# Eight places for the sample steps' values, chunk scores on half the array's rows, state updates into a compact state

## The chip, the cores and the metric

The kernel runs on 1 core of a Trainium2 chip. The metric is the device time of one execution in microseconds; a kernel's time is the median of its runs. The core's engines run side by side, each through its own list of instructions: TensorE (PE, with its weight loads as PEld), VectorE (DVE), ScalarE (ACT), GpSimd (POOL), and SyncE (SP), which here issues the transfers by DMA. They meet at semaphores.

## The reference, cut to what matters

One step of a decoder with two layers, for 512 prompt tokens and 64 sample tokens (8 sequences of 8). Each layer adds a token mixing, a cross attention over 256 memory rows and a gated feed-forward. The change touches the mixing: three groups of heads (6 retention, 6 GLA, 4 mLSTM) run over the prompt in chunks of 128 tokens with a state per head, and over the samples with 8 states of their own. For retention:

```python
def step(S, inp):
    qc, kc, vc = inp
    s = jnp.einsum('bhid,bhjd->bhij', qc, kc) * decay
    o = jnp.einsum('bhij,bhjv->bhiv', s, vc) + jnp.einsum('bhid,bhdv->bhiv', qc, S) * q_decay
    S = S * chunk_decay + jnp.einsum('bhjd,bhjv->bhdv', kc * k_decay, vc)
    return S, o
```

GLA has a decay per key feature (32 per head), mLSTM a normaliser beside the state (a 65th column). Afterwards the heads' outputs are normalised, gated and multiplied by `w_out`. The final states are outputs too.

## The kernel before

A layer runs, in this order: the input projection (`w_in`, units of 512 KB of weights), the value projection (`w_v`, units 0 to 7), the mixing steps, the output projection (`w_out`), cross attention, feed-forward. The large products are split: ScalarE rounds a unit's weights into WH (`upper`), GpSimd makes the rest WL, and PE multiplies the high and low parts; PE waits for WL. Units go through a few slots, so a unit is loaded and split while the ones ahead of it are multiplied.

The mixing has 15 steps, `STEPS`: chunk 0 to 3 and then the samples (chunk 4), each for the groups 0 (3 pairs of heads), 1 (3 pairs) and 2 (2 pairs). Two heads of a pair lie on the partitions 0 to 63 and 64 to 127. Step s consists, on PE, of `scores(s)` and `keys(s)` (transposes of the keys), `back(s - 3)` (transposes of finished outputs) and `outputs(s - 1)`, which multiplies scores by values and queries by state, and then keys by values for the state's update; between them stand parts of the memory projections, so that PE has work while VectorE and ScalarE do the step's rest. The order of each engine is written out by hand.

`scores` of a prompt step multiplies K of a pair (128 rows, two heads) with QE: the queries of the two heads spread apart, with zeros in the other head's half, twice as wide. ScalarE makes QE in `queries_apart`, two copies per step, one step ahead. GLA's scores go by 32 tokens, each with its own keys KG. The state ST of a pair is kept as a block-diagonal matrix of 128 by 128 (130); the update multiplies all 128 key columns of a pair by all 128 value columns, so VectorE's `update_state` takes three operations: PSUM times a half mask, state times decay, sum.

In the sample steps 12 to 14, `own_outputs` multiplies by eight states at once and updates them by KTT and VB, a pair's values spread over the eight sequences (256 KB). VB comes from the DRAM tensor `own_values` (`diag` in the code), which is zeroed once at the start (2 MB from ZERO) and gets the values of each layer written on its diagonal. VB has three places: pairs 0 to 2 are loaded during the prompt steps, pairs 3 to 5 and 6, 7 after the products that free the places. SyncE issues these loads in line with other transfers, among them the memory values' store from VOUT, the prompt states' stores (`p_st`), the reload of the residual XT, the sample states' stores and the `w_out` units, and waits ahead of each for what it needs:

```python
sp.wait_ge(vout_stored.sem, vout_stored.at(l, 16))
sp.wait_ge(st_done.sem, st_done.at(l, 3 * NC))
```

Semaphores used below: `mb_done` counts the steps whose update products are through PE, `st_done` the steps whose state VectorE has updated, `oc_ready` outputs taken from PSUM, `mem_used` parts of the memory projections, `pre_sub` GLA chunks' prepared decays, `sc_stored` the sample states' stores. ScalarE waits for all three of these stores ahead of the weights of the norm behind the mixing. Lines: L636 the helper of PE's matmuls, L850 and L926 its transposes, L1157 ScalarE's helper, L1130 GpSimd's part of the split, L1586 the gate in the input projection, L1942 to L1953 the update of a prompt state, L1959 to L1979 of the sample states, L472 the loads of VB, L507 the zeroing.

## Time and profile before

| | |
|---|---|
| median of 3 runs | 2069.11 us (2066.54 to 2072.26) |
| profiled execution | 2069.55 us |
| its span | 2067.4 us |
| PE busy | 1978.1 us, 96% of the span |
| DVE, ACT, POOL busy | 891.9, 594.6, 649.6 us |
| mean granted clock of PE | 0.974 |

The span is what the profile covers, from the first to the last instruction; 2.15 us lie outside it. In a timeline a row is a run of like instructions on one engine, with its start, its length, its source line, what it writes and reads (`out<-in`), the tile of the array for matmuls (`128*128` is the whole array), the shape of the moving operand, and the number of instructions.
### The profile page before, as it was taken

Reading aid. Unit: us, or ns where it says so; the run is one execution under the profiler, and the core shown is the slowest. Engines: PE = TensorE matmul, PEld = TensorE weight load, DVE = VectorE, ACT = ScalarE, POOL = GpSimd, SP = SyncE. Lnnn points to the kernel's source line nnn. Section 1 sums busy time; section 2 is a strip of 40 time slices with the busy share of each in tenths; the row PEclk is TensorE's granted clock in tenths of the full one; section 3 lists DMA queues with packets and bytes.
Section 4 is the critical chain, followed back from the end, with each engine's and each line's share of the span. In section 5 each row is a group of like instructions: output and inputs, shape, how many; then the busy total and the mean of one; then the engine's idle time right before and its main releaser. Section 6 shows DMA issues by size and latency. Waiting matters only on the chain.

```text
span 2067.4 us, 32603 instructions
## 1 busy us (share of the span) xinstructions
PE 1978.1 (96%) x14294; PEld 1833.1 (89%) x14294; DVE 891.9 (43%) x1270; ACT 594.6 (29%) x835; POOL 649.6 (31%) x311
## 2 busy tenths in 40 slices
PE   7999999899999999999999999998989999999996
PEld 7997786698699999999999978758977999999996
DVE  5537677443343320332336477763442533113324
ACT  4113622232342221222321255212332422212221
POOL 3333012242034334333433320123411433343332
PEclk9999899799999999999999998979999999999998
DMA  5432222545222222222244222245261222222221
GB/s 194 148 112 73 96 73 90 193 185 206 82 83 82 82 86 88 83 83 81 92 172 131 83 91 85 73 152 229 95 250 35 81 82 83 91 84 85 85 85 67
DMA packets 67989, 224.99 MB, mean 109 GB/s; under 512 B 13525, under 2 KB 16249, under 8 KB 66313
## 3 DMA queue, kind: packets, MB, share of 16 engines
q1 hardware_dynamic: 67848, 222.91, 31.4%
q8 instruction: 113, 1.85, 0.4%
q14 instruction: 28, 0.22, 0.0%
HBM read 202.96 MB, written 16.38 MB: 106 GB/s over the span
## 4 chain that ended last, share of the span: by engine, by line
PE 83%; DVE 7%; DMA 4%; ACT 3%; POOL 1%; issue 1%; SPq 1%; DVEq 0%; ACTq 0%
PE PS L636 81%; DMA RAW<-in_w_out 2%; POOL WL L1130 1%; DMA VB<-own_values 1%; DVE CY L1658 1%; DVE RS L1495 1%; DVE CY L1659 1%; DVE XL L1485 1%; ACT WH L1157 1%; ACT V L1157 1%; SPq L598 0%; PE PS L850 0%; DVE S L2105 0%; ACT PX L1157 0%; DMA out_mem_v<-VOUT 0%
## 5 line engine op out<-in xcount | busy, mean ns | idle before, releaser
L1130 POOL TENSOR_TENSOR WL<-RAW,WH 128x1024 fp32r<-128x1024 f32 (+1 forms) x244 | 601.2, 2464 | 1084.1 <-ACT WH L1157 1084.0
L636 PE MATMUL PS<-XH,WH 128*128 128x288 f32 x2880 | 621.7, 298 | 22.0 <-POOL WL L1130 19.7
L636 PE MATMUL PS<-XH,WL 128*128 128x288 f32 x2880 | 618.6, 296 | 0.0
L636 PE MATMUL PS<-XL,WH 128*128 128x288 f32 x2880 | 618.0, 296 | 0.0
L1157 ACT ACTIVATE WH<-RAW 128x1024 fp32r<-128x1024 f32 x244 | 258.6, 1060 | 1009.4 <-PE PS L636 985.7
L636 PEld LDWEIGHTS PS<-XH,WH 128*128 128x128 f32 x2880 | 466.2, 190 | 27.9 <-POOL WL L1130 22.8
L636 PEld LDWEIGHTS PS<-XL,WH 128*128 128x128 f32 x2880 | 465.9, 190 | 0.0
L636 PEld LDWEIGHTS PS<-XH,WL 128*128 128x128 f32 x2880 | 465.9, 189 | 0.0
L636 PE MATMUL PS<-HH,WH 128*128 128x288 f32 x704 | 151.0, 296 | 3.6 <-DVE FT L2173 3.6
L636 PE MATMUL PS<-HH,WL 128*128 128x288 f32 x704 | 150.8, 296 | 0.0
L636 PE MATMUL PS<-HL,WH 128*128 128x288 f32 x704 | 150.7, 296 | 0.0
L2173 DVE TENSOR_TENSOR FT<-PS,RS 128x576 f32<-128x576 f32 x44 | 33.3, 758 | 235.5 <-PE PS L636 235.5
L636 PEld LDWEIGHTS PS<-HH,WH 128*128 128x128 f32 x704 | 113.3, 189 | 4.4 <-DVE FT L2173 4.4
L636 PEld LDWEIGHTS PS<-HL,WH 128*128 128x128 f32 x704 | 113.5, 189 | 0.0
L636 PEld LDWEIGHTS PS<-HH,WL 128*128 128x128 f32 x704 | 113.4, 189 | 0.0
L2180 DVE TENSOR_TENSOR HL<-FT,HH 128x576 fp32r<-128x576 f32 x44 | 93.3, 2120 | 33.4 <-ACT HH L1157 33.4
L2183 DVE TENSOR_TENSOR XT<-PS,XT 128x576 f32<-128x576 f32 x32 | 22.8, 753 | 187.8 <-PE PS L636 187.8
L1142 POOL TENSOR_SCALAR S<-S 128x6 f32<-128x6 f32 (+3 forms) x30 | 6.1, 202 | 304.6 <-DVE S L2018 304.6
L1529 DVE TENSOR_TENSOR XT<-PS,XT 128x576 f32<-128x576 f32 x32 | 24.2, 756 | 137.5 <-PE PS L636 137.5
L2168 DVE TENSOR_TENSOR FT<-PS,RS 128x576 f32<-128x576 f32 x44 | 33.3, 758 | 91.6 <-PE PS L636 91.6
L636 PE MATMUL PS<-WH,XH 128*128 128x512 f32 x160 | 63.7, 398 | 5.3 <-POOL WL L1130 5.3
L1495 DVE TENSOR_TENSOR RS<-RS,SQ 128x576 f32<-128x576 f32 x49 | 53.4, 1089 | 29.0 <-ACT SQ L1157 28.0
(252 smaller groups left out, 2084.2 us busy)
## 6 DMA issues: line engine op xcount, KB each, us to landing
RAW<-in_w_gu SPq DMA_DIRECT2D x88, 512.0 KB, 3.2
RAW<-in_w_dn SPq DMA_DIRECT2D x48, 512.0 KB, 3.2
RAW<-in_w_in SPq DMA_DIRECT2D x44, 512.0 KB, 3.3
KV<-in_cache_k SPq DMA_DIRECT2D x32, 512.0 KB, 8.2
KV<-in_cache_v SPq DMA_DIRECT2D x32, 512.0 KB, 5.0
MW<-in_w_xk SPq DMA_DIRECT2D x16, 512.0 KB, 4.2
RAW<-in_w_v SPq DMA_DIRECT2D x16, 512.0 KB, 3.2
RAW<-in_w_out SPq DMA_DIRECT2D x16, 512.0 KB, 5.5
```

The lines of the kernel that those rows point to most:

```text
L636: return nc.tensor.matmul(out, lhsT=lhsT, rhs=rhs, start=start, stop=stop)
L1130: nc.gpsimd.tensor_tensor(WL[:, s, w], RAW[:, r, w], WH[:, s, w].bitcast(f32), ALU.subtract).then_inc(split_done.sem, 1)
L1157: return nc.scalar.activation(out, in_, func, **kw)
L1485: stt(XL[:, k, :], XT[:, k, :], gain(name, k), XH[:, k, :].bitcast(f32), ALU.mult, ALU.subtract).then_inc(xl_ready.sem, 1)
L1495: tt(RS[:, :], RS[:, :], SQ[:, k % 2, :], ALU.add).then_inc(used.sem, 1)
L1529: tt(two(XT[:, b, :]), halves(b % 2), two(XT[:, b, :]), ALU.add).then_inc(gemm_evac.sem, 1)
L1658: stt(CY[:, 0:SEQ], UP[:, b, j:j + SEQ], wj, CY[:, 0:SEQ], ALU.mult, ALU.add).then_inc(dve_step.sem, dve_step.tick())
L1659: last = stt(sample_cy, US[:, b, :, j:j + 8], wj, sample_cy, ALU.mult, ALU.add)
L2168: tt(two(FT[:, b % 2, :]), halves(0), two(RS[:, :]), ALU.mult).then_inc(gemm_evac.sem, 1)
L2173: tt(two(FT[:, 2 + b % 2, :]), halves(1), two(RS[:, :]), ALU.mult).then_inc(gemm_evac.sem, 1)
L2180: tt(HL[:, b, :], FT[:, 2 + b % 2, :], HH[:, b, :].bitcast(f32), ALU.subtract).then_inc(hl_ready.sem, 1)
L2183: tt(two(XT[:, b, :]), halves(b % 4), two(XT[:, b, :]), ALU.add).then_inc(gemm_evac.sem, 1)
```

## The change

1. QE goes. `scores` of a prompt step multiplies head by head: 64 rows of K with 64 rows of Q, each head on its half of the array's rows, and the two halves into different banks (`scores_place`). VectorE masks them accordingly. Group 2 gets a wait for `st_done(s - 1)` ahead of its scores.
2. The update multiplies 64 key columns with the 64 (65) value columns of the same head and writes to that head's half of the partitions. VectorE updates a compact state SCP in two operations. ScalarE copies SCP into the block-diagonal ST (`state_apart`, two copies per step) for the next chunk; `outputs` and the next update wait for that (`sd_ready`).
3. VB has eight names in six places (two are used again for pairs 6 and 7), in regions that are free by then. Pair 0 as before; 3 and 1 behind `pre_sub(4)`; 2 and 4 behind `mem_used(16)`; 5 behind the memory values' store; 6 and 7 behind `mb_done(13)`. The load of XT moves from behind `mb_done(13)` to behind `mb_done(14)`.
4. The zeroing transfer of layer 0 is issued ahead of the `w_in` units 3 to 10.
5. ScalarE splits unit 5 of `w_v` ahead of the gates' sigmoids and unit 6 behind the fourth of them.
6. The second unit of the output projection is taken in 4 and 4 pieces instead of 6 and 2 around the end of the first, and the last state update on VectorE comes behind the last gate.

```diff
+                if l == 0:
+                    sp.wait_ge(diag_zero.sem, 1)
+                    sp.dma_start(diag.ap().rearrange("t h b v -> (t h b v)").rearrange("(p x) -> p x", p=128),
+                                 ZERO[:, :]).then_inc(diag_zero.sem, 16)
                 units("in", "w_in", 3, 4)
                 units("in", "w_in", 4, 11)
-                if l == 0:
...
+        def scores_place(s, e):
+            if STEPS[s][1] < 2:
+                return SCORE_BANK[s % 2] + e, 0
+            return ((SCORE_BANK[s % 2], 0), (KEY_BANK[s % 2], 256))[e]
...
-                    if c < NC:
-                        pe.wait_ge(qe_ready.sem, qe_ready.at(l, s + 1))
+                    if grp == 2 and 2 <= s < 3 * NC:
+                        pe.wait_ge(st_done.sem, st_done.at(l, s - 1))
...
-                                mm(both[:, :, w], KG[:, p, i, :], QE[:, s % 2, p, :, w], True, True)
+                                for e in range(2):
+                                    r = slice(64 * e, 64 * e + 64)
+                                    b, at = scores_place(s, e)
+                                    mm(bank(b, at + CH * p + 32 * i, 32), KG[r, p, i, :],
+                                       QT[r, p0 + p, t0 + 32 * i:t0 + 32 * i + 32], True, True)
                         elif c < NC:
-                            mm(both, KT[:, p0 + p, t0:t0 + L], QE[:, s % 2, p, :, :], True, True)
+                            for e in range(2):
+                                r = slice(64 * e, 64 * e + 64)
+                                b, at = scores_place(s, e)
+                                mm(bank(b, at + CH * p, CH), KT[r, p0 + p, t0:t0 + L], QT[r, p0 + p, t0:t0 + L],
+                                   True, True)
...
+                    if c >= 1:
+                        pe.wait_ge(sd_ready.sem, sd_ready.at(l, s - 2))
...
-                        last = mm(bank(update_bank(s, p), 2 * W * p, 2 * W), KTT[:, par, 128 * p:128 * p + 128],
-                                  V[:, c, vcol:vcol + 2 * W], True, True)
+                        for e in range(2):
+                            vcol = 128 * (p0 + p) + 64 * e if grp < 2 else 768 + 130 * p + 65 * e
+                            r = slice(64 * e, 64 * e + 64)
+                            last = mm(bank(update_bank(s, p), W * p, W)[r], KTT[:, par, 128 * p + 64 * e:128 * p + 64 * e + 64],
+                                      V[:, c, vcol:vcol + W], True, True)
...
-                out_part(1, 0, 6)
+                out_part(1, 0, 4)
                 out_part(0, 6, KB)
-                out_part(1, 6, KB)
+                out_part(1, 4, KB)
...
                 evacuate_v(0)
+                upper("v", 5)
...
-                    if p == 1:
-                        upper("v", 5)
-                    elif p == 5:
+                    if p == 3:
                         upper("v", 6)
...
+                def state_apart(s):
+                    p0, n = GROUPS[STEPS[s][1]]
+                    W = 65 if STEPS[s][1] == 2 else 64
+                    act.wait_ge(st_done.sem, st_done.at(l, s + 1))
+                    act.wait_ge(mb_done.sem, mb_done.at(l, s + 1))
+                    for half in range(2):
+                        r = slice(64 * half, 64 * half + 64)
+                        last = do(ST[r, p0:p0 + n, W * half:W * half + W], SCP[r, p0:p0 + n, 0:W], ACT.Copy)
+                    last.then_inc(sd_ready.sem, 1)
...
-                queries_apart(0)
                 for i in range(len(STEPS) + 1):
...
-                    queries_apart(i + 1)
...
+                    if 2 <= i <= 3 * NC - 2:
+                        state_apart(i - 2)
...
-                        tt(tmp.rearrange("p (q e v) -> p q e v", q=n, e=2), u,
-                                COLS[:, COL["half"]:COL["half"] + 2].unsqueeze(1).unsqueeze(3).broadcast_to([128, n, 2, W]),
-                                ALU.mult).then_inc(dve_step.sem, dve_step.tick())
...
-                        tt(st, st, spread(cd, [128, n, 2 * W], 2), ALU.mult).then_inc(dve_step.sem, dve_step.tick())
+                        tt(st, st, spread(cd, [128, n, W], 2), ALU.mult).then_inc(dve_step.sem, dve_step.tick())
                         dve.wait_ge(dve_step.sem, dve_step.at(l))
-                        tt(st, st, tmp.rearrange("p (q v) -> p q v", q=n), ALU.add).then_inc(st_done.sem, 1)
+                        tt(st, u, st, ALU.add).then_inc(st_done.sem, 1)
...
-                update_state(N - 1)
                 gate(N - 1)
                 outputs_lower(6, 8)
+                update_state(N - 1)
                 next_norm(1, "xattn", "out")
```

The order on SyncE's queue from the loads of VB to the first `w_out` units of layer 0, before (rows 107 to 122; the number behind VB is that of the place, 116 to 118 being the three; the semaphores waited for stand in brackets):

```order
107 L472 DMA VB_116<-own_values 64x1024
108 L472 DMA VB_117<-own_values 64x1024 [waits ma_done]
109 L472 DMA VB_118<-own_values 64x1024
110 L565 DMA SCM<-in_scm 128x1040 [waits mb_done]
111 L567 DMA out_mem_v<-VOUT 128x2048 [waits mv_out]
112 L573 DMA out_p_st<-ST 64x6x64 [waits vout_stored,st_done,kout_stored1,kout_stored0]
```

```order
116 L472 DMA VB_116<-own_values 64x1024 [waits mb_done]
117 L472 DMA VB_117<-own_values 64x1024
118 L472 DMA VB_118<-own_values 64x1024
119 L580 DMA XT<-in_x 128x4608
120 L582 DMA out_s_st<-SC 128x1536 [waits st_done]
121 L472 DMA VB_116<-own_values 64x1024 [waits mb_done]
122 L472 DMA VB_117<-own_values 64x1024
```

and changed, the same stretch (116 to 123 are the pairs 0 to 7):

```order
107 L480 DMA VB_116<-own_values 64x1024
108 L480 DMA VB_119<-own_values 64x1024 [waits pre_sub]
109 L480 DMA VB_117<-own_values 64x1024
110 L480 DMA VB_118<-own_values 64x1024 [waits mem_used]
111 L480 DMA VB_120<-own_values 64x1024
112 L577 DMA SCM<-in_scm 128x1040 [waits mb_done]
113 L579 DMA out_mem_v<-VOUT 128x2048 [waits mv_out]
114 L480 DMA VB_121<-own_values 64x1024 [waits vout_stored,kout_stored1,kout_stored0]
```

```order
119 L480 DMA VB_122<-own_values 64x1024 [waits mb_done]
120 L480 DMA VB_123<-own_values 64x1024
121 L594 DMA out_s_st<-SC 128x1536 [waits st_done]
122 L596 DMA XT<-in_x 128x4608 [waits mb_done]
123 L458 DMA RAW<-in_w_out 128x1024 [waits split_done] x2
```

Five of the eight loads now stand ahead of the memory values' store, one directly behind it and ahead of the prompt states' stores, and the load of XT behind the store of SC.

On ScalarE behind the first half of the value projection (V is the evacuation of the values, WH<-RAW the split of a weight unit, SW<-GT a sigmoid of a gate), before:

```order
52 L1157 ACTIVATE V<-PS,S_99 64x512
53 L1157 ACT_TABLE_LOAD [waits rope_done]
54 L1157 ACTIVATE SW<-GT 128x576 [waits gemm_evac]
55 L1157 ACTIVATE SW<-GT 128x576 [waits rope_done,gemm_evac]
56 L1157 ACTIVATE WH<-RAW 128x1024 [waits unit_done,raw_loaded0]
57 L1157 ACTIVATE SW<-GT 128x576 [waits gate_ready,rope_done,gemm_evac] x4
```

and changed:

```order
52 L1179 ACTIVATE V<-PS,S_99 64x512
53 L1179 ACTIVATE WH<-RAW 128x1024 [waits unit_done,raw_loaded0]
54 L1179 ACT_TABLE_LOAD [waits rope_done]
55 L1179 ACTIVATE SW<-GT 128x576 [waits gemm_evac]
56 L1179 ACTIVATE SW<-GT 128x576 [waits rope_done,gemm_evac]
57 L1179 ACTIVATE SW<-GT 128x576 [waits gate_ready,rope_done,gemm_evac] x2
```

The split of unit 5 moved ahead of the table load and two sigmoids.

On PE at the first prompt steps (QE the spread queries, KT and KG keys, KDG keys with decay, ST the state), before:

```order
826 L636 MATMUL PS<-QE,KT 128x256 [waits r_ready,v_ones,g_ready,qe_ready,m_ready,wi_used]
827 L636 MATMUL PS<-QE,KT 128x256 x2
828 L850 MATMUL PS<-IDENT,KT 128x128 x3
829 L636 MATMUL PS<-QE,KG 128x2x32 [waits pre_done,qe_ready]
830 L636 MATMUL PS<-QE,KG 128x2x32 x11
```

and changed:

```order
826 L647 MATMUL PS<-QT,KT 128x128 [waits r_ready,g_ready,v_ones,m_ready,wi_used]
827 L647 MATMUL PS<-QT,KT 128x128 x5
828 L867 MATMUL PS<-IDENT,KT 128x128 x3
829 L647 MATMUL PS<-QT,KG 128x32 [waits pre_done]
830 L647 MATMUL PS<-QT,KG 128x32 x23
```

The wait for QE is gone; there are twice as many matmuls, of half the width and on half the rows.

## Rows read from the trace of the kernel before

**Rows 1.** the page's chain that ended last: share of the span by engine.

```profile
PE 83%; DVE 7%; DMA 4%; ACT 3%; POOL 1%; issue 1%; SPq 1%; DVEq 0%; ACTq 0%
```

**Rows 2.** timeline of VectorE and TensorE, first input units (start us, us, engine ...).

```profile
70.54 0.76 DVE L1586 SCALAR_TENSOR_TENSOR GT<-PS,RS 128x576 f32<-128x576 f32 x1 [12.92 <-DMA own_values<-ZERO]
...
71.44 0.50 PE L636 MATMUL PS<-XH,WH 128*128 128x288 f32 x2 [1.41 <-DVE GT L1586]
...
79.28 0.54 PE L636 MATMUL PS<-XH,WH 128*128 128x288 f32 x2 [1.22 <-POOL WL L1130]
```

**Rows 3.** timeline of TensorE and ScalarE, value projection, layers 0 and 1.

```profile
197.36 0.80 PE L636 MATMUL PS<-WH,XH 128*128 128x512 f32 x1 [2.65 <-POOL WL L1130]
...
207.42 1.06 ACT L1157 ACTIVATE WH<-RAW 128x1024 fp32r<-128x1024 f32 x1 [2.03 <-PE PS L636]
...
1214.70 0.50 PE L636 MATMUL PS<-WH,XH 128*128 128x512 f32 x1 [2.65 <-POOL WL L1130]
...
1222.67 1.04 ACT L1157 ACTIVATE WH<-RAW 128x1024 fp32r<-128x1024 f32 x1
```

**Rows 4.** TensorE by shape, prompt loop, layer 0 (busy us, mean ns | idle).

```profile
L636 PE MATMUL PS<-QE,KG 128*128 128x64 f32 x96 | 11.2, 273 | 0.0
L636 PE MATMUL PS<-QE,KT 128*128 128x256 f32 x40 | 10.4, 391 | 1.6 <-ACT QE L1157 1.6
...
L636 PE MATMUL PS<-V,KTT 128*128 128x128 f32 x48 | 7.1, 284 | 0.0
...
L636 PE MATMUL PS<-QT,KT 64*64 64x64 f32 x12 | 0.6, 226 | 0.0
```

**Rows 5.** timeline of TensorE, prompt loop and first sample values, layer 0.

```profile
302.62 3.60 PE L636 MATMUL PS<-MW,MN 128*128 128x512 f32 x8
...
348.50 1.02 PE L636 MATMUL PS<-MW,MN 128*128 128x512 f32 x2
349.45 0.56 PE L636 MATMUL PS<-QT,KT 64*64 64x64 f32 x12
...
358.59 2.74 PE L636 MATMUL PS<-VB,KTT 64*64 64x512 f32 x12
```

**Rows 6.** timeline of TensorE and VectorE, sample steps, layers 0 and 1.

```profile
355.41 0.49 PE L850 MATMUL PS<-IDENT,KDG 128*64 128x128 f32 x3 [1.13 <-DVE ST L1953]
...
371.27 4.52 PE L636 MATMUL PS<-VB,KTT 64*64 64x512 f32 x9 [6.19 <-DMA VB<-own_values]
...
378.75 1.89 DVE L1968 TENSOR_TENSOR SCG<-PS,SCG 128x512 f32<-128x512 f32 x3
...
382.07 1.98 PE L636 MATMUL PS<-VB,KTT 64*64 64x512 f32 x4 [1.93 <-DMA VB<-own_values]
...
386.74 0.85 PE L636 MATMUL PS<-XH,WH 128*128 128x288 f32 x2
...
1369.84 0.49 PE L850 MATMUL PS<-IDENT,KDG 128*64 128x128 f32 x3 [1.13 <-DVE ST L1953]
...
1387.01 3.60 PE L636 MATMUL PS<-VB,KTT 64*64 64x512 f32 x9 [1.38 <-DMA VB<-own_values]
...
1398.20 1.98 PE L636 MATMUL PS<-VB,KTT 64*64 64x512 f32 x4 [3.23 <-DMA VB<-own_values]
```

**Rows 7.** stretches: busy PE, PEld, DVE, ACT, POOL; granted clock; DMA, GB/s.

```profile
365.00:370.00 5.00, 0.08 (x4) 0.00 (x0) 2.85 (x7) 0.00 (x0) 2.50 (x2) 0.74 1.04 228
...
1375.00:1380.00 5.00, 5.00 (x16) 1.46 (x13) 0.18 (x1) 0.00 (x0) 0.00 (x0) 0.50 0.25 53
```

**Rows 8.** chain of waits through the sample steps, layer 0.

```profile
352.99 6.37 DMA out_mem_v<-VOUT
363.54 7.68 DMA VB<-own_values
377.19 4.84 DMA VB<-own_values
```

**Rows 9.** timeline of SyncE's queue, output projection, layer 0.

```profile
392.94 0.34 SPq L590 DMA_DIRECT2D out_s_stm<-SCM  x1
```

More of the change, by code:

```diff
@@ L208, in build @@
         MNEG, W2 = place("MNEG", [4, NT], r_e), place("W2", [16, 384], r_e + 2304)
-        VB = [place(f"VB{i}", [64, 2, DEC_B, 64], at) for i, at in enumerate((r_v + 6144, r_e, r_e + 4096))]
+        VB = [place(f"VB{i}", [64, 2, DEC_B, 64], at) for i, at in enumerate(
+            (r_v + 6144, r_e, r_x, r_xl, r_x + 4096, r_x + 8192, r_v + 6144, r_e))]
+        SCP = place("SCP", [128, PAIRS, 65], r_e + 6912)
         SS = place("SS", [128, 4, 2, NMEM], r_e)
-        QE = place("QE", [128, 2, 3, 2, CH], r_e)
         QZ = place("QZ", [128, KB, DEC_B, 32], r_mix)
@@ L320, in build @@
         diag_stored = sig("diag_stored")
-        vb_loaded = sig("vb_loaded")
+        vb_loaded = [sig(f"vb_loaded{i}") for i in range(2)]
         sc_loaded = sig("sc_loaded")
@@ L433, in prompt_state @@
         def prompt_state(p0, n, w, half):
-            return ST[64 * half:64 * half + 64, p0:p0 + n, w * half:w * half + w]
+            return SCP[64 * half:64 * half + 64, p0:p0 + n, 0:w]
         @block.sync
@@ L502, in _ @@
                 sp.dma_start(M0[:, :], t["m0"][l]).then_inc(lay_loaded.sem, 16)
-                units("in", "w_in", 3, 4)
-                units("in", "w_in", 4, 11)
                 if l == 0:
@@ L508, in _ @@
                                  ZERO[:, :]).then_inc(diag_zero.sem, 16)
+                units("in", "w_in", 3, 4)
+                units("in", "w_in", 4, 11)
                 for b in range(6):
@@ L545, in _ @@
                 else:
-                    sp.wait_ge(vb_loaded.sem, vb_loaded.at(l, 0))
+                    for loaded in vb_loaded:
+                        sp.wait_ge(loaded.sem, loaded.at(l, 0))
                 for n in range(6, MEM_UNITS):
@@ L577, in _ @@
                 sp.wait_ge(mb_done.sem, mb_done.at(l, 13))
-                for p in range(3):
-                    own_values_in(3 + p, p)
-                sp.dma_start(XT[:, :, :], t["x"] if l == 0 else o["y"]).then_inc(xt_loaded.sem, 16)
+                own_values_in(6)
+                own_values_in(7)
                 sp.wait_ge(st_done.sem, st_done.at(l, 13))
@@ L899, in own_outputs @@
                                False, True)
-                    pe.wait_ge(vb_loaded.sem, vb_loaded.at(l, 16 * (p0 + n)))
+                    loaded = vb_loaded[grp % 2]
+                    pe.wait_ge(loaded.sem, loaded.at(l, 80 if grp == 2 else 48))
                     if grp >= 1:
@@ L905, in own_outputs @@
                             k = KTT[0:NS, par, 128 * p + 64 * e:128 * p + 64 * e + 64]
-                            last = mm(bank(update_bank(s, p))[64 * e:64 * e + 64], k, VB[p][:, e, :, :], True, True)
+                            last = mm(bank(update_bank(s, p))[64 * e:64 * e + 64], k, VB[p0 + p][:, e, :, :], True, True)
                             if grp == 2:
@@ L1306, in _ @@
                 do(KDG[:, :, :], KDG[:, :, :], ACT.Exp, scale=1.0 / 16).then_inc(gk_exp.sem, 1)
-                do(QE[:, :, :, :, :].rearrange("p a q e i -> p (a q e) i"), spread(IDENT[:, :], [128, 12, CH], 1),
-                   ACT.Copy, scale=0.0).then_inc(act_step.sem, act_step.tick())
                 memory_key_copy(2)
@@ L1889, in mask_scores @@
                         m = sm
-                    if c < NC:
-                        last = tt(sm, ps, m, ALU.mult)
+                    if c < NC and grp < 2:
+                        ps = PS[:, 512 * q:512 * q + 1024].rearrange("p (e x) -> p e x", e=2)[:, :, 0:CH * n]
+                        last = tt(sm.rearrange("p (q e) i -> p q e i", e=2), ps.rearrange("p e (q i) -> p q e i", q=n),
+                                  m.rearrange("p (q e) i -> p q e i", e=2), ALU.mult)
+                    elif c < NC:
+                        for e in range(2):
+                            b, at = scores_place(s, e)
+                            own = sm.rearrange("p (q e) i -> p q e i", e=2)[:, :, e, :]
+                            last = tt(own, bank(b, at, CH * n).rearrange("p (q i) -> p q i", q=n), own, ALU.mult)
+                            if e == 0:
+                                last.then_inc(dve_step.sem, dve_step.tick())
                     else:
```

50 lines of the change are left out of this document (21 added, 29 removed).

## The prediction

> **What bounds the kernel now.** I read the chain of waits first: TensorE (PE) carries 83% of it and DMA 4% [rows 1]. A change can therefore gain in two ways only: by taking PE's own work away, or by removing a stall that stands in PE's rows as idle time in brackets. I went through the places that the diff touches and looked at those brackets: the first input units [rows 2], the value projection [rows 3], the twelve prompt steps, where PE waits once, at the first, and otherwise only its work counts [rows 4, 5], and the three sample steps behind them [rows 6 to 8]. Where a bracket names DMA, the chain says which transfer it was and what was queued ahead of it [rows 8]. The sum is made against the profiled execution: span 2067.40 and 2.15 around it, 2069.55 us, 0.44 above the median 2069.11; I leave that difference out. About 0.3% (6 us) is what a measurement here can tell from no change.
>
> **The zero fill moved up (layer 0).** DVE's gate waits 12.92 us for the zeroing transfer, and PE then stands 1.41 and 1.22 us [rows 2]. Moved ahead of weight unit 3, the transfer ends long before that gate, so -2.6. It delays units 3 to 10 in the queue; PE has units 0 to 2 to work on meanwhile. If this cover fails the gain is used up (0); I take -2.6.
>
> **Unit 5 of the value projection split earlier.** PE waits 2.65 us in both layers [rows 3]. ScalarE's split of the unit now comes right behind the evacuation, ahead of a table load and two sigmoids, so most of the stall goes. What is late next is ScalarE's chain to the forget gates behind unit 7. In layer 0 that split waited 2.03 us for PE, so the chain comes forward by as much and no more: -2.1 (0 to -2.65). In layer 1 the same split waits for nothing [rows 3]: the chain stays and PE waits later instead, 0 (+0.5 to -0.5). The new clearing of the compact state on VectorE lies beside this.
>
> **No spread queries.** The first scores wait for ScalarE's two copies into QE: 1.6 us in layer 0, the last column of its group [rows 4], and the same again in layer 1. Nothing stands in their place: -3.2 for both layers. In the later steps these copies were hidden already. ScalarE's two new copies per step (the compact state laid apart) are wanted by the outputs three steps on, and a step has 3.60 us of PE work in its memory matmuls alone [rows 5]; hidden. ScalarE waits for VectorE's update ahead of them, but does them a step after that update; what is queued behind, keys' decays and memory copies, is due later still. The new wait ahead of the mLSTM scores is for VectorE's update of the step before the last, which also gets two operations instead of three: 0.
>
> **Scores and updates in smaller tiles.** This is PE work. Spacing of one instruction, from busy time less one instruction's own length [rows 4]: GLA scores (11.2 - 4 x 0.273)/92 = 0.110; other scores (10.4 - 8 x 0.391)/32 = 0.227; updates (7.1 - 8 x 0.284)/40 = 0.121. After, there are 192, 80 and 128 instructions in a layer, where there were 96, 40 and 64 (each matmul in f32 is two). The nearest row is the sample step's scores, already on 64x64 tiles: 12 instructions in 0.56 us, one 0.226 long, so (0.56 - 0.23)/11 = 0.030 apart for 64 columns loaded and 64 moved [rows 4, 5]; for 128 columns I take twice that, 0.060. GLA: 192 x 0.060 - 96 x 0.110 = +1.0. Other scores: 80 x 0.060 - 40 x 0.227 = -4.3. Updates: 128 x 0.030 - 64 x 0.121 = -3.9; that two column halves run side by side also shows in the values' matmuls, 12 in 2.74 us against 0.43 for one of the memory projection ((3.60 - 1.02)/6) [rows 5]. A change of tile shape costs something: two memory matmuls ahead of a 64x64 block take 0.95 to the block's start (348.50 to 349.45) instead of 0.86. With a little behind the block, 0.12 for each of 24 blocks in a layer: +2.9. Together -4.3 a layer, -8 for both. Bounds: with no price for the shape and GLA at 0.055 per instruction, -8.6 a layer, -17; with weight loads that don't overlap at all (0.110 for 128 columns, the GLA row, 0.055 for 64), GLA +10.5, other scores -0.3, updates -0.7, shapes +2.9, so +12.4 a layer, +25. I take -8, by the row on tiles of 64 rows, the only one that shows such tiles.
> The Trainium skill, "TensorE: Matmul & The Clock Gate", section "LDWEIGHTS (loading the stationary operand)", has load time go by columns, whatever the rows; GLA's twice as many loads would by that rule alone be the +25 bound, unless two row halves load at once. The 64x64 row above, 0.030 where 64 columns by the GLA row take 0.055, speaks for their doing so.
>
> **Sample steps.** The second stall, 1.13 us, waits for VectorE's three-operation state update [rows 6]; one operation less and half the width, about -0.6 a layer, -1.2. Then the values' loads. In layer 0 PE waits 6.19 and 1.93, in layer 1 1.38 and 3.23 us [rows 6]. The chain shows why: the memory-value store (6.37 us), four state stores, then three loads into places that were still in use, 7.68 us to land; later two more, 4.84 [rows 8]. With eight places all but three loads go out during the prompt steps. Pair 5 goes right behind the memory-value store at 359.4, lands at about 364 to 365, when PE wants it (371.27 - 6.19 = 365.1): stall 0 to 0.6. Pairs 6 and 7 go out behind the products of step 12 (358.59 + 2.74 = 361.3 [rows 5]), some 10 us ahead of need. What comes next is VectorE's state update of step 13: it ends at 380.64 (378.75 + 1.89) [rows 6], some 3.9 us behind the matmuls that it reads (371.27 and twice 2.74, since the clock was at half).
> What this gives hangs on PE's clock. The granted clock was 0.74 right in layer 0's stall and 0.50 in layer 1 from 1375 on, where PE was busy all the time with 64-row tiles [rows 7]: the lower of its two levels, 1.2 against 2.4 GHz. Full clock throughout, layer 0: 365.1 + 2.7 + 3.9 + half of (386.74 - 382.07) = 374.0 for the start of the output projection instead of 386.74, -12.7; layer 1, where the way from the state wait to the last values takes 28.36 (1398.20 - 1369.84) instead of 26.66 (382.07 - 355.41), 1.7 more to give, -14.4. Half clock as in layer 1 before: layer 0 loses 6 us of what the stalls give, about -1.5, and layer 1 gains its 1.38 and some 2.3 of 3.23, -3.7. So -5 to -27; I take -15, a clock that falls midway.
>
> **Output projection.** The second unit's weights wait on ScalarE for all three sample state stores. The last of them is issued 6.2 us behind the projection's start (392.94 - 386.74 [rows 6, 9]), ahead of the last gate on VectorE; now the update stands behind the gate and two lower halves of the split, which I estimate at 4 to 5 us more. PE may wait 2 us longer in each layer; a projection that starts at a fuller clock, and transposes behind four pieces instead of six, give about as much back. 0 (+4 to -5). The load of XT, put behind step 13, is wanted some 10 us into the projection; hidden.
>
> **Sum:** -2.6 - 2.1 - 3.2 - 8 - 1.2 - 15 = -32.1; 2069.55 - 32 = 2037.5, call it 2038.
>
> **Rivals.** (a) *Full clock through both sample stages*: -27 instead of -15, 2026. For: the stalls go in which the clock fell in layer 0; against: in layer 1 it fell in busy time. (b) *Half clock throughout, or the sample gain handed on to the store that the output projection waits for*: -5, 2048. (c) *Row halves don't load weights at once*: +25 instead of -8, 2071, within 0.3% of before. Against it stands the 64x64 row [rows 5]. (d) *Slower: a tile's second instruction waits for its first to leave.* Each f32 matmul is two instructions on the same half, and if the load cannot pass the one in flight, load and movement add: scores 0.22 (80 x 0.22 - 9.1 = +8.5), GLA 0.110 + 0.027 (+15.7), updates 0.055 + 0.055 (+6.3), shapes +2.9, a layer +33, both +67 in place of -8: 2112. It decides from about a third of this on. Against: the same row, 0.030 apart where this mechanism gives 0.08. The Trainium skill, "TensorE: Matmul & The Clock Gate", section "The mechanism" in its part on packing, has a load overlap matmuls in flight only where the row group differs; the sample row disagrees for tiles of 64 columns, and no row has 128. (e) *The values still arrive late* because the earlier loads meet memory-key stores: the stall of 6.19 stays, near 2050; the queue in the prompt steps speaks against it.
>
> **How the numbers follow.** Forecast, clock falling midway, 2031 to 2046: 0.50. (a) 0.14. (b) and (e) 0.20. (c) 0.09. (d) 0.07. The range 2024 to 2060 leaves out (c), (d) and the best end of (a), about 0.2. Faster by over 0.3%: 0.50 + 0.14 + 0.20 and a little of (c), 0.87. Same: most of (c), 0.06. Slower: (d), 0.07.
>
> **What would show it.** Right: no bracket at the gate near 70 us, none above 0.7 at unit 5 in layer 0, none at the first scores; the prompt loop about 4 us shorter in each layer; no DMA in the brackets of the sample steps. Wrong: GLA scores above 3.5 us in a step; a new wait of PE for VectorE or ScalarE in the loop; the granted clock at 0.5 through both sample stages; a wait for weights over 4 us in the output projection.

## The result, and the profile after

The changed kernel takes 2053.44 us in the median of 4 runs (2051.83 to 2058.93), against 2068.78 for the kernel before on the same chip: a ratio of 0.9926 (95% interval 0.9906 to 0.9945), 15.3 us less. It is faster, as forecast, but by half of the 31 us that the prediction had. The profiled execution took 2051.83 us (span 2049.72, mean granted clock 0.976), 17.7 less than the profiled execution before. The runs of the changed kernel spread over 7 us, more than some of the terms below are worth. So the steps are read from traces, by the start of one and the same PE instruction in each, and a kernel's verdict from its median.

The page's chain by engine. Its shares add up to 84% of the span, those of [rows 1] to 100%, so the two can't be set side by side share by share; PE leads in both and DMA has a few per cent:

```profile
PE 72%; DVE 5%; DMA 2%; ACT 2%; issue 1%; SPq 1%; POOL 1%; DVEq 0%; ACTq 0%
```

Time on PE from stage to stage, in us (worked out from the traces; "sample steps" runs from the second scores of the samples to the output projection's first product; the row of layer 1 that ends at the first scores takes in its input projection, that of layer 0 begins within the value projection):

```
stage                          before   after  r_after  u_zero    u_vb  u_scores   u_gla   best1
first input units               68.34   65.51    65.50   68.63   65.48     65.49   65.50   65.48
rest of input projection, L0    75.41   77.20    77.20   77.20   77.20     77.20   77.20   77.20
values to first scores, L0      88.37   83.88    83.73   84.57   83.35     85.30   84.51   83.89
input and values to scores, L1 213.72  212.26   212.26  211.51  211.47    214.14  211.37  212.24
prompt steps, L0                99.36   99.08   102.30  102.27  103.95     99.36   96.69   96.69
prompt steps, L1                99.37   99.13    99.13  103.96  103.96     99.36   96.70   96.69
sample steps, L0                33.03   21.58    24.78   20.16   29.22     21.17   31.88   21.56
sample steps, L1                34.72   30.82    25.31   24.61   32.12     22.70   24.74   21.61
output projection, units 0-1 L0 17.57   18.17    18.78   18.18   18.87     17.84   18.56   15.53
output projection, units 0-1 L1 16.66   17.59    18.54   17.87   17.54     18.90   17.94   15.46
```

Of the 18.6 us between the two profiled executions on these marks, 15.4 come from the sample steps, 6.0 from the values and the first scores, 1.0 from the input projection, 0.7 from the output projection's later units, and 0.5 from the prompt steps, where 8 were forecast. 1.5 went back in the output projection's first two units and 3.4 behind it, in cross attention up to the feed-forward, which the change does not touch. There the granted clock was 0.50 for three stretches of 3.4 us in the changed kernel (from 499.9, 523.8 and 1534.2 us) and for one before (from 517.6), and half of the 6.8 us between them is 3.4: the clock took this back, too. Behind the last mark 0.9 goes back.

PE's idle time at the places of the prediction (timeline; start, length, line, out<-in, array tile, moving operand, count, idle before). Unit 5 and what came later in its place, layer 0, against [rows 3]:

```profile
193.78 0.50 PE L647 MATMUL PS<-WH,XH 128*128 128x512 f32 x1 [0.25 <-POOL WL L1152]
...
217.96 2.29 PE L647 MATMUL PS<-AG,W 16*128 16x288 f32 x4 [2.31 <-ACT V L1179]
```

The sample steps of layer 0, against [rows 6], and the wait in the output projection:

```profile
348.87 0.49 PE L867 MATMUL PS<-IDENT,KDG 128*64 128x128 f32 x3 [0.53 <-DVE SCP L1978]
...
359.78 2.74 PE L647 MATMUL PS<-VB,KTT 64*64 64x512 f32 x12
...
366.81 1.08 PE L647 MATMUL PS<-VB,KTT 64*64 64x512 f32 x4 [0.93 <-DVE SCG L1993]
...
369.36 0.51 PE L647 MATMUL PS<-XH,WH 128*128 128x288 f32 x2
...
387.53 0.85 PE L647 MATMUL PS<-XH,WH 128*128 128x288 f32 x2 [3.32 <-POOL WL L1152]
```

No bracket names VB any more; what is left ahead of the last values is VectorE's state update, as forecast.

The prompt steps of layer 0 by shape, against [rows 4] (busy us, mean ns | idle), and one GLA block, two update blocks and an mLSTM block of scores:

```profile
L647 PE MATMUL PS<-QT,KG 64*128 64x32 f32 x192 | 11.5, 273 | 0.0
...
L647 PE MATMUL PS<-QT,KT 64*128 64x128 f32 x80 | 8.1, 292 | 0.0
...
L647 PE MATMUL PS<-V,KTT 128*64 128x64 f32 x96 | 4.5, 230 | 0.0
```

```profile
274.39 2.87 PE L647 MATMUL PS<-QT,KG 64*128 64x32 f32 x48
...
279.95 0.57 PE L647 MATMUL PS<-V,KTT 128*64 128x64 f32 x12
280.45 3.70 PE L647 MATMUL PS<-MW,MN 128*128 128x512 f32 x8
...
292.25 0.94 PE L647 MATMUL PS<-QT,KT 64*128 64x128 f32 x12
```

Spacings from these blocks: GLA (2.87 - 0.273)/47 = 0.055; other scores (0.94 - 0.292)/11 = 0.059; updates (0.57 - 0.230)/11 = 0.031. The prediction had 0.060, 0.060 and 0.030. So the tiles of 64 rows are on average as cheap as forecast, and still the loop gained 0.3 us instead of 4.3. Two things stand against it. First, the block behind the update became longer: 3.70 for eight memory matmuls where [rows 5] had 3.60. Second, the granted clock. Stretches of layer 0's prompt steps, before, after, and after's third GLA block with what follows it (us; busy PE, PEld, DVE, ACT, POOL; granted clock; DMA, GB/s):

```profile
254.00:352.00 98.00, 97.65 (x583) 75.20 (x584) 72.59 (x143) 25.31 (x48) 15.86 (x22) 1.00 0.24 75
```

```profile
249.00:346.00 97.00, 97.00 (x778) 72.62 (x774) 64.72 (x138) 21.16 (x44) 15.82 (x22) 0.98 0.27 79
...
299.00:302.00 3.00, 3.00 (x49) 2.76 (x48) 0.00 (x0) 0.00 (x0) 1.19 (x2) 0.99 0.52 173
302.10:305.10 3.00, 3.00 (x15) 3.00 (x16) 1.89 (x3) 0.00 (x0) 0.00 (x0) 0.50 0.02 8
```

Before, the loop ran at 2.4 GHz throughout. After, PE is busy in every microsecond and yet falls to the lower level (0.50, that is 1.2 GHz) right behind a GLA block. There lies the question for the experiments.

### The profile page after: what moved, and what is told of

Its sections match the earlier page's. It is cut to its first block, busy times and chain, and to the rows that moved or that the text cites. A ratio compares the mean times of both kernels' runs of the same rounds, so it can differ in the third digit from the quotient of the medians.

```text
span 2049.7 us, 33416 instructions
## 1 busy us (share of the span) xinstructions
PE 1973.9 (96%) x14694; PEld 1828.0 (89%) x14694; DVE 873.9 (43%) x1256; ACT 582.1 (28%) x821; POOL 648.1 (32%) x311
## 4 chain that ended last, share of the span: by engine, by line
PE 72%; DVE 5%; DMA 2%; ACT 2%; issue 1%; SPq 1%; POOL 1%; DVEq 0%; ACTq 0%
PE PS L647 71%; DMA RAW<-in_w_out 2%; SPq L609 0%; POOL WL L1152 0%; DVE CY L1676 0%; DVE CY L1677 0%; DVE S L2130 0%; ACT PX L1179 0%; PE PS L867 0%; ACT WH L1179 0%; ACT V L1179 0%; DVE XL L2056 0%; DMA out_s_stm<-SCM 0%; PE PS L1072 0%; DVE XT L2230 0%
```

## The experiments

All ratios are against the kernel before on the same chip, with 95% intervals. No kernel leaves out a part of the computation.

**The changed kernel again.**

> The changed kernel again, unaltered, as the partner of the runs beside it and of the four undone parts. Theory A (half-row GLA scores pull the granted clock to half at places that differ from execution to execution): 2049 to 2058, a mean granted clock of 0.972 to 0.977, and one to three half-clock stretches in each prompt loop of the trace. Rival (the stretches of the first trace were a chance): none in the loops.

2052.49 us (2051.61 to 2057.75), 0.9919 [0.9906, 0.9932]. The result stands. Its profile shows the loop of layer 0 at 102.30 us with this stretch, so the clock falls there in another execution too, and for longer:

```profile
248.00:350.00 102.00, 101.46 (x789) 75.90 (x787) 66.45 (x142) 21.21 (x44) 15.85 (x22) 0.95 0.27 79
```

Five profiles have this loop (after, r_after, u_zero, u_vb and t_early: ten loops). In them the prompt steps take 99.08 to 103.96 us, on average 101.8, where before took 99.4. They hold 21 stretches at 0.50, one to three in a loop and 9.2 us a loop on average. Loops with 3.41 us of them take 99.1 us, loops with 13.65 take 104.0, so 0.47 us is lost per microsecond at 0.50, or 4.3 a loop. Every one of the 21 begins between 0.2 us ahead of the end of a GLA block and 0.7 us behind it. The six profiles whose GLA scores are on 128 rows with 64 columns moved (before, u_scores, u_gla, best1 and its two variants) have none in twelve loops.

**All chunk scores back to spread queries on 128 rows.**

```diff
+                    if c < NC:
+                        pe.wait_ge(qe_ready.sem, qe_ready.at(l, s + 1))
...
-                                    mm(bank(b, at + CH * p + 32 * i, 32), KG[r, p, i, :],
-                                       QT[r, p0 + p, t0 + 32 * i:t0 + 32 * i + 32], True, True)
+                                mm(both[:, :, w], KG[:, p, i, :], QE[:, s % 2, p, :, w], True, True)
...
-                                mm(bank(b, at + CH * p, CH), KT[r, p0 + p, t0:t0 + L], QT[r, p0 + p, t0:t0 + L],
-                                   True, True)
+                            mm(both, KT[:, p0 + p, t0:t0 + L], QE[:, s % 2, p, :, :], True, True)
```

> The changed kernel with all chunk scores back to spread queries on 128 rows, the compact updates kept. By the blocks of the two traces (retention 0.87 against 1.30, mLSTM with its exponents 1.50 against 2.02 a chunk): +0.95 a chunk, +7.6 in all, and the first scores' wait for ScalarE back, +3.3; less the GLA block's 2 to 3 and, if the half-row blocks pull the clock down, less 3.4. So 4 to 6 us slower than the changed kernel, about 2058; if the half-row scores were worth what the recorded sum has (3.3 a layer net of GLA and half the shape price, and 3.2 for the waits), some 8 us slower, 2061.

2042.22 us (2037.14 to 2051.51), 0.9876 [0.9854, 0.9898]: by the ratios 9 us faster than the changed kernel (r_after). That is the opposite of what was expected (4 to 8 us slower): the half-row scores as a whole cost time, though each of their spacings was right. In this kernel, too, the load of pair 1 goes out later, because QE takes its place.

**Only GLA's scores back to 128 rows.** Same edit, for group 1 alone; the load of pair 1 again goes out later.

> The changed kernel with the GLA scores alone back on all 128 rows (queries of the GLA steps spread apart by ScalarE, 24 instructions of 64 columns a step instead of 48 of 32); pair 1's values are loaded behind the last GLA scores. Theory A: the half-row GLA block is a loss twice over: 2.80 us a step instead of 2.62 with two changes of tile shape around it, some 0.3 us in each of 8 steps, and it is what pulls the granted clock to half for 3.4 us right behind it (302.0 in layer 0, the same place in layer 1), 1.7 a layer. Then about 6 us faster than the changed kernel, 2047, and no half-clock stretch in either prompt loop. Rival B: the half-clock stretch falls where it does by chance of phase; then some 2.5 us faster and a stretch at another place. Rival C (the recorded sum): the GLA block is worth +0.25 a step, 2 us in all, no effect on the clock.

2039.29 us (2037.17 to 2043.05), 0.9862 [0.9845, 0.9880], by the ratios 12 us faster than the changed kernel, twice what Theory A gave it from the trace with the fewest stretches. The loop's stretch:

```profile
249.00:345.00 96.00, 95.59 (x692) 71.61 (x691) 66.05 (x141) 25.28 (x52) 15.82 (x22) 1.00 0.27 80
```

The granted clock is 1.00 again, and both loops take 96.7 us. Against u_scores (99.36) this also gives the worth of the other half-row scores: 2.7 us a layer, near the prediction's 4.3 less eight changes of shape at 0.12, 3.3. So it is GLA's half-row scores alone that lose, and the loss is nearly all the clock's: of the 5 us between the loops (101.8 on average, 96.7) 4.3 are the stretches at 0.50, and at full clock GLA's block is 2.87 long instead of 2.79 in this kernel.

**Is it the 64 rows that go with the lower clock, or the block of 48 weight loads?** Two kernels. The first keeps 128 rows and the spread queries of the last kernel (the edit is against it), but moves 32 columns per load, so it has 48 instructions in a block like the changed kernel:

```diff
-                                mm(both[:, :, w], KG[:, p, i, :], QE[:, 0, p, :, w], True, True)
+                                for e in range(2):
+                                    mm(both[:, e, w], KG[:, p, i, :], QE[:, 0, p, e, w], True, True)
```

> As the run with GLA scores on all 128 rows (u_gla), but each head of a pair in an instruction of its own: 48 instructions of 32 columns a step on all rows, instead of 24 of 64. It tells apart what pulls the clock down. Theory A (little moving per load: 48 loads with 32 columns each): the block takes 48 x 0.110 = 5.3 us a step and half-clock stretches come back to the prompt loops, as many as with the heads one after the other (20 us in layer 0 there). Theory B (only half of the rows in use): the block takes 5.3 and the loops keep the full clock. Either way 8 x 2.6 = 21 us over u_gla, 2060; by A some 8 more.

2098.84 us (2097.53 to 2106.96), 1.0145 [1.0127, 1.0163], and both loops take 125.24 us. The stretch, and the blocks of the first and the last chunk:

```profile
249.00:373.00 124.00, 123.58 (x786) 98.31 (x784) 65.57 (x140) 25.39 (x52) 15.86 (x22) 0.85 0.21 61
```

```profile
250.42 6.72 PE L650 MATMUL PS<-QE,KG 128*128 128x32 f32 x48 [0.20 <-ACT QE L1183]
...
346.20 6.70 PE L650 MATMUL PS<-QE,KG 128*128 128x32 f32 x48
```

The clock falls more (0.85) on the whole array, so half rows are not needed for it to fall. What this kernel shares with the changed one is the block of 48 loads with 32 columns moved behind each, where u_gla has 24 with 64 and keeps 1.00; its block is also twice as long, which this run does not tell apart. It came out 31 us above the higher of the two times expected (2068): the clock fell inside each of the eight blocks, so they took 6.2 to 7.4 us instead of 5.3, and stayed low behind them, 38 us a loop in all. The second kernel keeps the half rows but does all of one head's instructions, then the other's:

```diff
-                            for i in range(4):
-                                for e in range(2):
+                            for e in range(2):
+                                for i in range(4):
```

> The changed kernel with the 48 GLA score instructions of a step in another order: the four blocks of one head, then the four of the other, instead of the heads in turn. Theory A (two row halves load weights at once, and only the turn of the halves lets them): the block takes 48 x 0.110 = 5.3 us instead of 2.80, +2.5 in each of 8 steps, 20 us slower, 2073. Rival B (loads on one half overlap as well): 2.80 again, no difference. Rival C (a load on 64 rows takes half the time in itself): 2.80 too; B and C would show one spacing of some 0.058.

2062.92 us (2055.16 to 2072.93), 0.9971 [0.9955, 0.9987]; loops of 109.41 and 112.62 us.

```profile
249.00:358.00 109.00, 108.43 (x788) 81.95 (x786) 66.40 (x143) 21.21 (x44) 15.85 (x22) 0.91 0.24 74
```

```profile
250.62 3.44 PE L647 MATMUL PS<-QT,KG 64*128 64x32 f32 x48
```

The longer block (3.44 instead of 2.87) goes with more of the lower clock. Its average of (3.44 - 0.273)/47 = 0.067 an instruction is not a spacing on one half. The block starts with one half alone (its first eight instructions are one head's), and there the weight loads come about 0.11 us apart, as on 128 rows [rows 4]; then the second head's loads run beside them, one half some four loads ahead of the other, and the last four come alone again, 0.112 apart. In the changed kernel the halves load in pairs from the start. The first 0.40 us of a block's weight loads, in g_seq and in the changed kernel (us; busy PEld, in brackets the number of loads; granted clock; DMA, GB/s):

```profile
250.60:251.00 0.40, 0.38 (x4) 1.00 1.14 297
```

```profile
250.02:250.42 0.40, 0.38 (x8) 1.00 0.39 123
```

So two halves do load at once, the premise of Theory A, but they need not take strict turns for it (3.44 us instead of its 5.3). Loads on one half come no closer than on the whole array, which Rivals B and C both needed.

**State updates back to 128 columns.**

```diff
-                        for e in range(2):
-                            vcol = 128 * (p0 + p) + 64 * e if grp < 2 else 768 + 130 * p + 65 * e
...
+                        last = mm(bank(update_bank(s, p), 2 * W * p, 2 * W), KTT[:, par, 128 * p:128 * p + 128],
+                                  V[:, c, vcol:vcol + 2 * W], True, True)
```

> The changed kernel with the state updates back to all 128 columns into the block-diagonal state (three VectorE operations, no copies on ScalarE). Recorded sum: updates -3.9 a layer, less half the shape price of 2.9, so 2.5 a layer plus 0.6 for the second stall: 6 us slower, 2059.5. Theory A: in the trace the update block takes 0.50 instead of 0.72 but 0.10 more ahead of it and 0.10 to 0.19 behind it, so nothing is left: 1 to 2 us slower by the second stall alone, 2055.

2047.34 us (2043.06 to 2057.51), 0.9909 [0.9885, 0.9933], where both sums had it slower; the interval holds that of the changed kernel, so the medians don't tell them apart, and the loops (104.18 and 99.26 us) differ by the clock. The same undo in a kernel whose loop keeps the full clock (best1, below) does tell:

> The kernel best1 (GLA scores on all rows, last update early) with the state updates back to 128 columns and three operations. Recorded sum: 2.5 a layer and 0.6 for the second stall, 6 us slower than best1, 2038.7. By the two loops without half-clock stretches (97.56 less 97.4 in the traces with and without compact updates): 0.15 a layer and 0.6 for the stall, 1.5 in all, 2034.

2036.59 us (2027.83 to 2047.71), 0.9840 [0.9809, 0.9871], beside 2032.63 with the compact updates; the intervals overlap. Its loops take 96.82 in both layers, against 96.69: the update's tiles are worth 0.13 us a layer, where the prediction had 3.9 less the price of 12 changes of shape, about 2.5.

**The zeroing back behind the input units.**

```diff
+                units("in", "w_in", 3, 4)
+                units("in", "w_in", 4, 11)
                 if l == 0:
```

> The changed kernel with the zeroing transfer back behind weight unit 10. Recorded step: 2.6 us slower, 2056. What the traces show: before, TensorE ran its matmuls 0.130 us apart from the stall at 79 us to the end of the input projection (166 us), after it 0.1333 throughout, so that 2.9 us of lead at 90 us had become 1.2 at 166. Theory A: the stall itself sets TensorE into the closer spacing, and moving the transfer is worth 1.2: 2054.6, and the trace shows 0.130 again behind the stall. Rival B: the closer spacing was a chance of that execution; then the trace shows 0.1333 and the cost is 2.6 to 2.9.

2051.40 us (2045.99 to 2054.61), 0.9917 [0.9900, 0.9933]: not to be told from the changed kernel. In the trace the stall is back, and the first input units take 3.1 us more:

```profile
71.13 0.51 PE L647 MATMUL PS<-XH,WH 128*128 128x288 f32 x2 [1.40 <-DVE GT L1604]
...
79.03 0.53 PE L647 MATMUL PS<-XH,WH 128*128 128x288 f32 x2 [1.28 <-POOL WL L1152]
```

**The loads of pairs 3 to 7 late again.** They go back behind the memory values' store and the products of steps 12 and 13, in the eight places.

```diff
-                own_values_in(5)
...
+                for p in range(3):
+                    own_values_in(3 + p)
...
+                own_values_in(6)
+                own_values_in(7)
```

> The changed kernel with the loads of the pairs 3 to 7 issued as late as before (3 to 5 behind the prompt states' stores and step 12's products, 6 and 7 behind step 13's); places and all else as changed. Recorded sum: 7.5 us a layer, 15 in all, so about 2068. The stage from the second own scores to the output projection took 33.0 and 34.7 us before and 20 to 32 in ten stages of the changed kernel and its variants (mean 25): by that 8.5 a layer, 2070. Rival: the stalls come back but hide behind half-clock work, under 8 in all.

2066.13 us (2059.37 to 2071.41), 0.9976 [0.9965, 0.9986], by the medians 13.6 us above the changed kernel, by the ratios 12. The stalls of [rows 6] are back in layer 0, and in layer 1 (5.36 and 1.71 us) larger than before; layer 0's:

```profile
367.65 4.53 PE L646 MATMUL PS<-VB,KTT 64*64 64x512 f32 x9 [4.78 <-DMA VB<-own_values]
...
378.00 1.08 PE L646 MATMUL PS<-VB,KTT 64*64 64x512 f32 x4 [1.62 <-DMA VB<-own_values]
```

So without the early loads nearly nothing of the change's gain is left.

**The wait in the output projection.** PE's 3.3 us wait there (387.53 in layer 0, the same in layer 1) is for the weights of the third unit. It follows a chain through the last state update; in layer 1, in order of time:

```profile
1390.85 1.16 DVE SCM L1999
1392.04 1.29 DVE SCM L2002 x2
...
1393.45 2.64 DMA out_s_stm<-SCM
1396.12 1.06 ACT WH L1179
...
1397.25 2.36 POOL WL L1152
```

The update put back ahead of the last gate, and nothing else:

```diff
+                update_state(N - 1)
...
-                update_state(N - 1)
```

> The changed kernel with the last sample state update ahead of the last gate on VectorE, alone. In best1 the stretch from the output projection's start to its third unit's weights is 15.5 us in both layers, where the changed kernel has 18.2 and 17.6: 4.7 us in all, 2048. Rival: that came from the clock, and alone it gives under 2.

2047.41 us (2040.49 to 2054.86), 0.9895 [0.9877, 0.9913]. The first two units take 15.52 and 16.12 us instead of 18.17 and 17.59: about 2 us a layer, which the median bears out in size (5 us less), though the intervals overlap.

**Both together: GLA's scores on 128 rows, and the update ahead of the gate.**

> The changed kernel with GLA scores on all 128 rows and the last sample state update on VectorE ahead of the last gate again (pieces 4 and 4 kept). Theory: without the half-row GLA block 2039 as measured; the last update is then done in the 3.5 us in which VectorE otherwise waits for the last transposes, its store is issued some 4 us earlier, and the wait for the output projection's third-unit weights, 3.1 to 3.4 us a layer in all traces of the changed kernel, falls below 1: some 4 us more, 2035. Rival: the split of the last gate's output then comes later and holds TensorE by as much; 2039.

2032.63 us (2023.70 to 2040.67), 0.9813 [0.9791, 0.9836]: faster than both kernels, by 36.9 us than before and by about 20 than the change. The loop's granted clock is 1.00, and the wait in the output projection is 0.49:

```profile
249.00:344.00 95.00, 94.80 (x688) 71.17 (x684) 65.08 (x138) 25.10 (x52) 15.85 (x22) 1.00 0.26 79
```

```profile
382.36 0.53 PE L650 MATMUL PS<-XH,WH 128*128 128x288 f32 x2 [0.49 <-POOL WL L1155]
```

**The same with pieces of 6 and 2 in the output projection.**

```diff
-                out_part(1, 0, 4)
+                out_part(1, 0, 6)
...
-                out_part(1, 4, KB)
+                out_part(1, 6, KB)
```

> The kernel best1 with the output projection's second unit taken in 6 and 2 pieces as before. The last transposes stand at the same place; the pieces that wait for the last split come 1.6 us later. If the division matters, 1 to 2 us slower or faster in the stretch from the projection's start to the next weights; expected: under 1, the same time as best1.

2034.59 us (2029.63 to 2044.43), 0.9827 [0.9805, 0.9849], not told apart by the median. In the traces the first two units take 17.09 and 16.56 us instead of 15.53 and 15.46, so the 4 and 4 pieces give 1.1 to 1.6 a layer, and the later update took 2 of them back.

## Why the prediction fell short, point by point

**The step that failed is the term for scores and updates, -8.** It measured -0.5 in the profiled pair, and +2.5 a layer over the ten loops. Its spacings were right within 0.005 us. What it left out is that the clock of the loop hangs on what PE does in it: the prediction asked about the granted clock in the sample steps, where its rows showed 0.50, and took 1.00 for granted in the loop. GLA's half-row scores lower it in between one and three stretches of each loop, at places that vary from execution to execution. Without them the loop takes 96.7 us, with them 101.8 on average: 5 us a layer, 4.3 of it in the stretches. At full clock throughout, the changed loop would by this take about 97.5 us (101.8 - 4.3), 1.9 less than before, where 4.3 less was forecast; the rest of that gap is about the updates' part, below. The term accounts for most of the shortfall: with GLA's scores on 128 rows the kernel is 28 us faster than before by its ratio, near the 31 of the forecast. That half rows are not needed for the fall is shown by g_full48; why it falls at one place and not at another stays open.

**The updates' part, about -2.5 a layer with its shapes, was mis-sized too**: 0.13. The prediction priced a change of shape at 0.12 us a block from one row. In after's trace an update block is 0.50 long to the next start (279.95 to 280.45), 0.22 less than before, but some 0.10 comes back ahead of it and as much or more in the memory matmuls behind it. The Trainium skill, "TensorEngine Tiling (Array Packing)", section "Key Properties", says that switching the tiling mode drains the engine. The trace fits that, with some 0.1 us more on either side of a block, though it does not show the drain itself; the price is about what such a block saves.

**The rest of the loop's term held.** Retention's and mLSTM's half-row scores give 2.7 us a layer (u_scores against u_gla).

**Zeroing, -2.6**: 2.8 in the profiled pair, 3.1 against u_zero. In the profiled execution before, 1.8 of it seems lost behind, since its rest of the input projection took 75.41 us and that of every other kernel 77.20, u_zero with its stall included; that is no effect of the change (see the last section).

**Unit 5, -2.1 and 0, and the first scores, -3.2**: together -5.3 forecast, -4.5 and -1.5 measured. In layer 1 PE waits later, at the gates, as the prediction said.

**The second stall and the sample steps, -1.2 and -15**: the stall went from 1.13 to 0.53 in each layer, and the whole stage gave 11.5 and 3.9 us in the profiled pair. With r_after and u_zero the mean is 24.5 instead of 33.9, so -9.3 a layer, a little more than forecast; u_vb puts 12 to 14 us on the loads. Layer 1 of the profiled execution lost about 6 of it by chance: PE stood 4.07 us within the values' products and then ran at the lower clock.

```profile
1363.25 0.59 PE L647 MATMUL PS<-VB,KTT 64*64 64x512 f32 x1
1367.91 2.82 PE L647 MATMUL PS<-VB,KTT 64*64 64x512 f32 x6 [4.07 <-issue]
```

```profile
1370.00:1375.00 5.00, 5.00 (x71) 2.66 (x71) 1.68 (x2) 0.36 (x1) 0.00 (x0) 0.50 0.27 55
```

**The output projection, 0 (+4 to -5)**: +0.6 and +0.9. The mechanism was the one described, the store behind the later update, but it is the third unit's weights that wait for it, not the second's; the pieces gave back somewhat less than it took.

**The rivals.** (a) Full clock through the sample stages did not come. (b) lies near the result by its number, but not by its mechanism: the sample gain was neither lost nor handed on. (c) falls with the eight loads that two halves pass where one passes four, and (d) with loads on one half 0.11 apart instead of 0.137. (e) falls with the brackets, which no longer name VB. None of the four signs named for "wrong" came: GLA's scores stayed at 2.87 us a step at full clock, the loop has no new wait, and the projection's wait stayed under 4 us. The sign for "right" that did not come, a loop 4 us shorter, was the one that told.

## What to carry to other kernels

Before a matmul is cut into more weight loads with less moved behind each, price it at the lower clock as well: PE fell to it here while busy in every microsecond, and only the granted clock of a stretch showed it, neither busy time nor a bracket. Undo such a cut alone before judging the change as a whole, since the other cuts may be worth keeping. A change of tile shape around a block that itself takes 0.5 us eats what the block saves.

## What the runs showed of the hardware

```profile
q8 instruction: 116, 1.90, 0.4%
```

```profile
1365.30:1366.70 1.40, 0.00 (x0) 0.00 (x0) 0.95 (x3) 0.00 (x0) 0.53 (x1) 1.00 0.91 336
```

All ten idle times so marked in the sample steps of the kept traces (0.20 to 4.07 us; two each in after, r_after, u_zero and g_full48, one each in g_seq and t_early) end 1.3 to 1.6 us behind the end of such a packet. That they are waits for instructions follows from this timing alone; no run was made to force one. All ten stand in kernels with 29388 of these instructions; the seven traces with fewer have none, and one of the seven with as many (u_vb) has none either. Whether the number of instructions is the reason was not tried.

**The same matmuls run at two spacings.** In the profiled execution before, the 288-column matmuls behind the startup stall ran 0.130 us apart for the rest of the stage, in all others 0.133; u_gla, u_upd and g_seq show it in one feed-forward stage (207.06 instead of 212.3 us). These kernels do not differ in those stages. It moved a stage by 2 to 5 us, and with the clock's stretches it may well make up the spread of the runs; what sets it was not tried.
